# A transformer kernel in which VectorE takes over part of the modulation sums and the retention products are split into high and low parts

## What was changed

Three things change. The scores and the values of all heads become three fp32r products each: ScalarE copies the rotated q and k, the masked scores and the values to high parts (`QK_HI`, `PT_HI`, `VN_HI`), VectorE subtracts to low parts (`QK_LO`, `PT_LO`, `VN_LO`); the scores now wait for `head_low` where they waited for `roped`. A complete chunk of the modulation is transposed in blocks of 32 x 32 and reduced by VectorE (`row_sums`), and TensorE adds the remaining sums over partitions by four matmuls of 4 or 8 columns with a constant `every`, in place of 4 or 8 transposes. And ten chunks instead of twelve are formed in the heads, ten instead of eight later, with the pieces and the sums placed anew.

```diff
-EARLY = 12
+EARLY = 10
+EXTRA_AT = (2, 4, 6, 9, 11, 15, 16, 19)
...
+        def turned_sums(c):
+
+            return (at(3072, 1024) if c < EARLY else at(6144, 1024)), st[:, 32 + 32 * (c % 2):64 + 32 * (c % 2)]
...
+        PT_LO = sb("PT_LO", [P, 6, 256], F32R, arena_at)[:, :, :]
+        QK_LO = sb("QK_LO", [P, 4, 512], F32R, arena_at)[:, :, :]
+        QK_HI = [big_hi[:, 2048 * h:2048 * (h + 1)].rearrange("p (a b) -> p a b", a=4) for h in range(RH)]
+        VN_HI = sb("VN_HI", [P, 4, 512], F32R, arena_at + 4 * 4096)[:, :, :]
+        PT_HI = [big_hi[:, 2048 * h:2048 * h + 1536].rearrange("p (a b) -> p a b", a=6) for h in range(RH)]
+        VN_LO = [big_lo[:, 2048 * h:2048 * (h + 1)].rearrange("p (a b) -> p a b", a=4) for h in range(RH)]
...
                 act.activation(GT[:, 2:4, :], ps[:, a + 2:a + 4, :], ACT.Silu).then_inc(sem["g_read"], 1)
                 ahead(f"g1{h}")
+                act.wait_ge(sem["roped"], h + 1)
+                if h == RH - 1:
+                    act.wait_ge(sem["ada_used"], 2 * EARLY - 1)
+                act.activation(QK_HI[h], QKT, ACT.Copy).then_inc(sem["head_high"], 1)
                 ahead(f"va{h}")
+                act.wait_ge(sem["sc_read"], h + 1)
+                if h == RH - 1:
+                    act.wait_ge(sem["ada_used"], 2 * EARLY - 1)
+                act.activation(PT_HI[h], PT, ACT.Copy).then_inc(sem["head_high"], 1)
                 used(f"vb{h}")
-                act.activation(VN[:, :, :], ps[:, a:a + 4, :], ACT.Copy).then_inc(sem["v_read"], 1)
+                act.activation(VN_HI, ps[:, a:a + 4, :], ACT.Copy).then_inc(sem["head_high"], 1)
                 ahead(f"vb{h}")
 
...
+            dve.tensor_reduce(every[:, :], ident.rearrange("p (q n) -> p n q", q=4), AX.X, ALU.add)
...
@@ -1375,17 +1399,25 @@
                 r = len(rows_of(c))
                 dve.wait_ge(sem["at_full"], s.next("at_full"))
                 bias = cols[:, d * 48 + 4 * n:d * 48 + 4 * n + 4].unsqueeze(2).to_broadcast([P, 4, r])
-                m = mod[:, d, 4 * n:4 * n + 4, 0:r]
-                dve.tensor_reduce(m.rearrange("p j m -> p m j"), ps[:, b:b + r, :].rearrange("p m (j n) -> p m j n", j=4), AX.X, ALU.add)
-                drain()
-                op(m, m, bias, ALU.add).then_inc(sem["mod_ready"], 1)
+                sums = bank(b)[:, 0:4 * r].rearrange("p (m j) -> p j m", m=r)
+                op(mod[:, d, 4 * n:4 * n + 4, 0:r], sums, bias, ALU.add).then_inc(sem["mod_ready"], 1)
+
...
+            def row_sums(c):
+
+                assert s.count("extra") >= c - 1
+                r = len(rows_of(c))
+                turned, sums = turned_sums(c)
+                drain()
+                dve.transpose(turned[:, 0:512 * r], acc_of(c)[0][:, 0:r, :].rearrange("p m n -> p (m n)"))
+                drain()
+                dve.tensor_reduce(sums[:, 0:16 * r], turned[:, 0:512 * r].rearrange("p (g n) -> p g n", n=32), AX.X, ALU.add).then_inc(sem["row_sums"], 1)
+                drain()
 
...
                     i.then_inc(sem["ada_used"], 1)
+                    if ks[-1] == KD - 1:
+                        row_sums(c)
...
+            def value_low(h):
+                drain()
+                dve.wait_ge(sem["head_high"], 3 * h + 3)
+                lo(VN_LO[h], ps[:, head_banks(h)[0]:head_banks(h)[0] + 4, :], VN_HI).then_inc(sem["head_low"], 1)
...
                 ts(T1, dist, 0.0, None, ALU.max)
                 ts(T2, dist, -1.0, 0.0, ALU.mult, ALU.max).then_inc(sem["mask_arg"], 1)
+                if h:
+                    value_low(h - 1)
                 weigh()
                 ahead(f"qa{h}")
-                weigh()
                 if h:
                     value_norm(h - 1)
                 dve.wait_ge(sem["mask_exp"], h + 1)
@@ -1486,11 +1526,6 @@
                 ahead(f"qb{h}")
                 if h:
                     on_lo(h - 1)
-                else:
-                    weigh()
-                    ahead("g00")
-                    mod_sums(b + 2)
-                    weigh()
                 dve.wait_ge(sem["qk_read"], h + 1)
                 op(ROPE[:, 0:2, :], second, rs, ALU.mult)
                 op(ROPE[:, 2:4, :], first, rs, ALU.mult)
@@ -1502,15 +1537,17 @@
                 op(second, second, ROPE[:, 2:4, :], ALU.add).then_inc(sem["roped"], 1)
                 if h:
                     mod_sums(b)
-                    ahead(f"g0{h}")
-                    weigh()
+                ahead(f"g0{h}")
+                weigh()
+                if h:
                     mod_sums(b + 2)
-                    weigh()
-                    ahead(f"g1{h}")
+                weigh()
+                ahead(f"g1{h}")
+                weigh()
+                dve.wait_ge(sem["head_high"], 3 * h + 1)
+                lo(QK_LO, QKT, QK_HI[h]).then_inc(sem["head_low"], 1)
+                if h != 1:
                     mod_sums(b)
-                else:
-                    mod_sums(b)
-                    ahead("g10")
                 ahead(f"va{h}")
                 dve.wait_ge(sem["sc_full"], h + 1)
                 sc = ps[:, b:b + 3, :].rearrange("p b (h n) -> p (b h) n", h=2)
@@ -1519,7 +1556,8 @@
                 i.then_inc(sem["sc_read"], 1)
                 weigh()
                 ahead(f"vb{h}")
-                weigh()
+                dve.wait_ge(sem["head_high"], 3 * h + 2)
+                lo(PT_LO, PT, PT_HI[h])
...
@@ -1607,9 +1645,9 @@
 
             for i in range(14):
                 up(i)
-                if i in (3, 6, 9, 12):
+                if i in EXTRA_AT:
                     mod_sums(4 if i % 2 else 6)
-                weigh(2 if i % 3 == 2 else 3)
+                weigh(4 if i in (4, 9) else 3)
             ahead("d0")
             ahead("d1")
...
 
                 c = s.next("extra") - 1
-                acc, done = acc_of(c)
-                pe.wait_ge(sem["ada_used"], done)
-                for m in rows_of(c):
-                    for j in range(4):
-                        i = turn(bank(b + m)[:, j * P:(j + 1) * P], acc[:, m, j * P:(j + 1) * P])
+                n = 4 * len(rows_of(c))
+                pe.wait_ge(sem["row_sums"], c + 1)
+                for q in range(4):
+                    i = pe.matmul(ps[32 * q:32 * q + 32, b, 0:n], every[:, :], turned_sums(c)[1][:, 0:4 * n].rearrange("p (g q) -> p g q", q=4)[:, :, q], start=True, stop=True)
                 i.then_inc(sem["at_full"], 1)
...
             def values(h):
                 a = head_banks(h)[0]
-                pe.wait_ge(sem["v_read"], h + 1)
-                pe.wait_ge(sem["sc_read"], h + 1)
+                pe.wait_ge(sem["head_low"], 2 * h + 2)
                 for t in range(4):
                     keys = [(0, 0), (1, 1), (2, 2), (3, 3)] if t < 2 else [(4, 2), (5, 3)]
                     for n, (m, j) in enumerate(keys):
-                        i = pe.matmul(bank(a + t), PT[:, m, (t % 2) * P:(t % 2 + 1) * P], VN[:, j, :], start=(n == 0), stop=(n == len(keys) - 1))
+                        c = slice((t % 2) * P, (t % 2 + 1) * P)
+                        pe.matmul(bank(a + t), PT_HI[h][:, m, c], VN_HI[:, j, :], start=(n == 0), stop=False)
+                        pe.matmul(bank(a + t), PT_LO[:, m, c], VN_HI[:, j, :], start=False, stop=False)
+                        i = pe.matmul(bank(a + t), PT_HI[h][:, m, c], VN_LO[h][:, j, :], start=False, stop=(n == len(keys) - 1))
                 i.then_inc(sem["rpv_full"], 1)
 
             def values_turned(h):
...
                 feature(a + 2, f"g1{h}", 0, 0)
-                extra(b + 2)
+                if h:
+                    extra(b + 2)
                 used(feature(a + 3, f"g1{h}", 1, 0))
...
-                extra(b)
+                if h != 1:
+                    extra(b)
                 used(strip(a, f"va{h}", hT, 0, 4, (3,), False, False))
                 strip(a, f"vb{h}", hT, 4, 4, (0,), False, False)
-                pe.wait_ge(sem["roped"], h + 1)
+                pe.wait_ge(sem["head_low"], 2 * h + 1)
                 mod_read()
                 sc = ps[:, b:b + 3, :].rearrange("p b (h n) -> p (b h) n", h=2)
                 for t, (j, q0) in enumerate(((0, 0), (1, 0), (2, 0), (3, 0), (2, 256), (3, 256))):
+                    k, q = slice(j * P, (j + 1) * P), slice(q0, q0 + 256)
                     for c in range(2):
-                        i = pe.matmul(sc[:, t, :], QKT[:, 2 + c, j * P:(j + 1) * P], QKT[:, c, q0:q0 + 256], start=(c == 0), stop=(c == 1))
+                        pe.matmul(sc[:, t, :], QK_HI[h][:, 2 + c, k], QK_HI[h][:, c, q], start=(c == 0), stop=False)
+                        pe.matmul(sc[:, t, :], QK_HI[h][:, 2 + c, k], QK_LO[:, c, q], start=False, stop=False)
+                        i = pe.matmul(sc[:, t, :], QK_LO[:, 2 + c, k], QK_HI[h][:, c, q], start=False, stop=(c == 1))
                 i.then_inc(sem["sc_full"], 1)
```

(51 more changed lines are left out.)

## The computation

```python
s_lat, s_ctx = silu(c), silu(c_ctx)            # two rows of 1024
mod_l = split(s_lat @ ada_w[i] + ada_b[i], 6)  # six vectors of 1024, for each of two layers
mod_c = split(s_ctx @ ada_w[i] + ada_b[i], 6)
h = rms_norm(x) * (1 + mod[1]) + mod[0]
...
# retention, per head (4 heads, key width 256, value width 512), context 256 + latent 256 tokens
att = einsum('bihd,bjhd->bhij', q, k) * decay_mask      # scores
o   = einsum('bhij,bjhv->bihv', att, v) + ...           # values
y   = (group_norm(o) * silu(g)) @ w_out
```

## Baseline

| | before |
|---|---|
| median of 3 runs | 2001.05 us (2000.29 to 2001.33) |
| profiled execution: its time, its span | 2000.79 us, 1999.0 us |
| PE (TensorE matmul) busy | 1969.6 us, 99% |
| DVE (VectorE) busy | 1307.4 us, 65% |
| ACT (ScalarE) busy | 845.2 us, 42% |
| granted TensorE clock, mean share of full speed | 0.998 |
| chain that ended last | PE 88%, DVE 5%, ACT 2%, DVEq 2% |

### Its profile

The page is one execution under the profiler, slowest core; times in us unless marked ns, Lnnn a source line. Parts: engine busy times, 40 slices in busy tenths (PEclk is TensorE's granted clock), DMA queues, the critical chain, the costliest instruction groups (busy, mean ns, idle before and its releaser), DMA issues.

```text
span 1999.0 us, 25463 instructions
## 1 busy us (share of the span) xinstructions
PE 1969.6 (99%) x10289; PEld 1647.0 (82%) x10289; DVE 1307.4 (65%) x1561; ACT 845.2 (42%) x1006; POOL 75.7 (4%) x130
## 2 busy tenths in 40 slices
PE   8999999999999999999999999999999999999998
PEld 6878778788888888877778888898888888988886
DVE  4887978555554453677776655676865677687565
ACT  5332332124232222446665544564544446445442
POOL 0000000000111001000000000000000000000000
PEclk9999999999999999999999999999999999999999
DMA  9544444253644343332156655544665455546552
GB/s 357 198 135 147 147 152 157 93 178 92 205 143 158 111 136 125 116 106 85 64 145 193 195 186 183 173 166 148 229 197 194 159 191 170 174 168 217 195 188 75
DMA packets 251527, 322.36 MB, mean 161 GB/s; under 512 B 10369, under 2 KB 166322, under 8 KB 250642
## 3 DMA queue, kind: packets, MB, share of 16 engines
q1 hardware_dynamic: 235152, 262.77, 40.5%
q0 software_dynamic: 15184, 56.31, 8.3%
q10 hardware_dynamic: 1074, 1.66, 0.2%
HBM read 319.62 MB, written 1.07 MB: 160 GB/s over the span
## 4 chain that ended last, share of the span: by engine, by line
PE 88%; DVE 5%; ACT 2%; DVEq 2%; issue 1%; DMA 1%; ACTq 0%; SPq 0%
PE ps L2374 13%; PE ps L2375 13%; PE ps L2350 6%; PE ps L2922 6%; PE ps L3183 6%; PE ps L2388 5%; PE ps L2384 5%; PE ps L2385 5%; PE ps L2837 4%; PE ps L2298 3%; PE ps L3186 3%; PE ps L2453 2%; PE ps L2928 2%; PE ps L2932 2%; PE ps L2929 2%; PE ps L2840 2%
## 5 line engine op out<-in xcount | busy, mean ns | idle before, releaser
L1277 DVE TENSOR_TENSOR w_lo<-raw,w_hi 128x2048 fp32r<-128x2048 f32 (+1 forms) x236 | 534.6, 2270 | 211.0 <-ACT w_hi L644 210.5
L644 ACT ACTIVATE w_hi<-raw 128x2048 fp32r<-128x2048 f32 (+1 forms) x236 | 446.7, 1897 | 261.8 <-PE ps L2350 164.7
L2374 PE MATMUL ps<-w_hi,big_hi 128*128 128x512 f32 x760 | 298.2, 392 | 1.1 <-DVE big_lo L1762 0.9
L2375 PE MATMUL ps<-w_hi,big_lo 128*128 128x512 f32 x760 | 296.1, 390 | 0.0
L2384 PE MATMUL ps<-hT_hi,w_hi 128*128 128x512 f32 (+1 forms) x512 | 191.7, 379 | 1.0 <-issue 1.0
L2385 PE MATMUL ps<-hT_lo,w_hi 128*128 128x512 f32 (+1 forms) x512 | 190.2, 376 | 0.0
L2374 PEld LDWEIGHTS ps<-w_hi,big_hi 128*128 128x128 f32 x760 | 142.8, 188 | 30.3 <-DVE big_lo L1762 1.1
L2375 PEld LDWEIGHTS ps<-w_hi,big_lo 128*128 128x128 f32 x760 | 142.8, 188 | 28.8 <-issue 0.2
L3183 PE MATMUL ps<-h_both,w_hi 128*128 128x512 f32 x512 | 127.9, 392 | 0.0
L1399 DVE SCALAR_TENSOR_TENSOR raw<-front,const,raw 128x512 f32<-128x512 f32 x168 | 118.8, 748 | 7.0 <-issue 1.3
L2388 PE MATMUL ps<-hT_hi,w_lo 128*128 128x512 f32 (+1 forms) x512 | 119.8, 376 | 0.9 <-DVE w_lo L1277 0.9
(11 more groups left out here) (317 smaller groups left out, 3153.7 us busy)
## 6 DMA issues: line engine op xcount, KB each, us to landing
raw<-ffn_w_in SPq DMA_DIRECT2D x88, 512.0 KB, 5.1
raw<-w_in SPq DMA_DIRECT2D x80, 512.0 KB, 4.6
raw<-w_up SPq DMA_DIRECT2D x64, 512.0 KB, 4.7
raw<-w_down SPq DMA_DIRECT2D x64, 512.0 KB, 4.5
raw<-ret_w_in SPq DMA_DIRECT2D x48, 512.0 KB, 5.5
front<-ada_w POOLq DMA_DIRECT2D x24, 1024.0 KB, 5.5
raw<-ffn_w_out SPq DMA_DIRECT2D x40, 512.0 KB, 4.6
raw<-ada_w POOLq DMA_DIRECT2D x64, 256.0 KB, 4.1
```

Source lines behind the costliest of these rows:

```text
L644: act.activation(SPLIT_HI[PAIR_OF[u]][:, 0:m], raw[:, RAW_OF[u], 0:m], ACT.Copy).then_inc(sem["hi_ready"], 1)
L1277: op(SPLIT_LO[PAIR_OF[u]][:, 0:m], raw[:, RAW_OF[u], 0:m], SPLIT_HI[PAIR_OF[u]][:, 0:m].bitcast(F32), ALU.subtract).then_inc(sem["lo_ready ...
L2374: pe.matmul(out, x[0][:, t * P:(t + 1) * P], w, start=start, stop=False)
L2375: pe.matmul(out, x[1][:, t * P:(t + 1) * P], w, start=False, stop=False)
```

## Forecast, written ahead of the run

TensorE was taken to bound the kernel, busy for 1969.6 of 1999.0 us. About 20 us saved there, against about 5 us of new waiting in the heads, gave 1986 us, range 1979 to 1997.

## Measured

The edit cost 0.84% of the run time.

The changed kernel took 2017.64 us (2017.35 to 2018.15), the kernel before 2001.19 us: 1.0084 of it, 95% interval 1.0072 to 1.0096. It is slower by 16 us.

A forecast was written before the change was run, and what follows sets the result against it.

The forecast's parts named there:

- The savings: On TensorE in the four heads: values, scores and transposes together save about 20 us.
- 9 us from the values: Values in the heads: split products take 8.2 us for 10.46 us in f32, 2.2 us less a head.
- 4 from the scores: Scores in the heads: split products take 4.3 us for 5.34 us in f32, about 4 us less in four heads.
- 7 from the modulation sums: Modulation on TensorE: 128 transposes, about 15 us, become 80 small matmuls, estimated at half, so 7 us less.
- the term for waiting: Scores of each head wait for a split by ScalarE and VectorE: 1 to 2 us a head, about 5 us.
- one or two pieces had left the start of the head: VectorE, start of the head: one or two pieces given back, so the rotation comes sooner, but not before its products.
- The way to a slower time that I named: VectorE falls 6 us behind in every head and delays up-projection weight splits: 30 us lost, 20 gained, 2011 us; slower 0.07.
- VectorE is overloaded in a head as a whole: Rival in the experiments: VectorE has too much to do in a head, so a wait appears whatever the order; no chance given.

## Afterwards

### Why the prediction was wrong

I forecast 1986 us: 20 us saved on TensorE, 5 us of new waiting. The kernel took 2017.64 us against 2001.19 us.

**The main cause: in every head VectorE reaches what the scores need only after a third weighted piece, while TensorE waits.** A weighted piece is the multiply-adds on a part of a modulation chunk. The low part of q and k and the sum of the modulation chunk both stand behind the third one (5.2 to 5.9 us) and, in two of the four heads, behind the row sum that follows it (a transposition and a reduction, 2.5 us). In the last head the low part came 2.0 us later still, because ScalarE's high copy of q and k there waits for that piece. The scores waited 7.9, 4.5, 7.9 and 6.3 us, 26.6 us in all. With these two placed ahead of the piece in the first three heads, at equal work, the kernel took 1993.1 us, and only the last head, left as it was, still waited at its scores (6.3 us).

**The savings were about right.** I forecast 9 us from the values, 4 from the scores and 7 from the modulation sums. With f32 scores, no wait at them, and the rest of the change kept, the kernel took 1985.94 us: 15.3 us less than before, for values and modulation sums together. The values are about 8.8 us of this (two kernels that differ in them alone took 2012.75 and 2003.0 us, and 0.9 us of the difference lies ahead of any values); that leaves about 6.5 us for the modulation part. The rows bear this out roughly: eight transposes of a chunk took 0.79 us and the four small matmuls in their place 0.18, so twelve chunks before less ten after are 7.7 us. The scores give 4.99 less 4.31 us, 0.7 us a head, 2.7 us in all, but only at the full clock; I had read 5.34 us, the end of the last record, where the next product begins after 4.99. Together about 18 us.

**The step that failed is the term for waiting: 1 to 2 us a head, 5 us in all; it measured 26.6 us.** My own rows gave more: VectorE had 4 us to spare in the third head (261.4 to 265.3 us), and I listed 5.9 us for a piece, 2.4 us for a row sum and a subtraction, which I left without a price (it took 2.3 us), less 2.4 us for two reductions. That is 8.2 us on 4 us of slack. I took most of the difference off because one or two pieces had left the start of the head. In the third head that gave nothing back. VectorE stood idle for 3.9 us ahead of the rotation, for products of TensorE, and for another 2.9 us behind it (247.1 to 249.95 us), for a high part from ScalarE, which had itself waited 2.65 us for TensorE. The rotation ended about 25.4 us before TensorE was ready for the scores, in either kernel (239.85 to 265.27 us, 247.0 to 272.4 us). In the first head it did come sooner, 25.4 us ahead of that point where it had been 7.5, but there the pieces that had stood ahead of it now stood behind it, and the stretch from the rotation to the end of what the scores need grew from 3.7 to 33.3 us. I also counted one row sum in this stretch; the first and the third head have two. In the third head VectorE took 21.6 us from the end of the rotation to the end of what the scores need before (239.85 to 261.4) and 33.1 us after (247.0 to 280.1): 11.5 us more on 4 us of slack, and TensorE waited 7.9 us.

**A term was missing: the clock.** TensorE, idle for 4.5 to 7.9 us, ran most of the scores that followed at 1.2 GHz. They took 6.1, 6.75, 6.9 and 6.2 us, at the full clock 4.3 us each: 8.7 us more. With the wait filled by matmuls that compute nothing used the kernel took 2010.58 us, 7.1 us less, with the first head's scores no earlier (101.35 for 101.21 us). The Trainium skill, "TensorE: Matmul & The Clock Gate", section "Loop structure matters more than you think", warns of a loop in which TensorE stands idle in a long wait for a DMA and the matmul behind it runs cold. The trace agrees, here with a wait for VectorE: a mean clock of 0.59 to 0.68 in these stages against 1.00 ahead of them.

The sum closes: 26.6 us of waiting at the scores, 8.7 us of lower clock and 0.5 us of waiting at the values, less 18 us saved, is 17.8 us; the spans differ by 17.4 us.

**Both gates count.** With the scores put back to f32, so that no low part of q and k exists, the kernel still took 2003.0 us: the scores waited 13.0 us for the modulation sum. With the sum alone moved ahead of the piece it took 1985.94 us. The low part is a gate of its own as well: the second head has no such sum at this place and waited 4.5 us for the low part, and not at all with f32 scores.

**The way to a slower time that I named was half right**: VectorE fell 4.5 to 7.9 us behind at the scores of every head. It did not delay the up projections, where the two traces run level, 17.1 us apart at the first and 17.6 us at the second block. That VectorE is overloaded in a head as a whole, so that a wait appears in any order, is refuted by the two kernels that kept its work and altered the order alone: 24.5 us less with low part and sum ahead of the piece, 17.1 us less with f32 scores and the sum ahead of it. About 3 us of the first came back as waits at the values, so some of that load is real.

### What to carry to other kernels

Where a busy engine waits for a slower helper, add up the helper's work between the last input that it cannot have sooner and the result that is waited for; work taken away ahead of that input helps only as far as the input itself comes sooner. Count every semaphore in front of the waiting instruction, and put the results that it needs ahead of work that nobody waits for. A wait on TensorE of the length seen here, 4.5 to 7.9 us, is paid twice, once as idle time and once at the lower clock.

### What the hardware showed

A split product can be slower than what it replaces, if a wait precedes it: three fp32r products per f32 product took 4.3 us a head at the full clock against 4.99 us in f32, but 6.1 to 6.9 us when they started at the lower one. The wait does this, not the splitting: f32 scores behind a wait of 5.3 to 5.7 us took 6.5 to 7.6 us.

After a shorter wait the lower clock came in one case and not in another. The f32 scores of the last head waited 2.01 us for the modulation sum in the kernel with scores and values in f32, and 1.98 us in the kernel with the scores alone in f32; the products behind the first wait took 6.75 us at a mean clock of 0.75, those behind the second 5.07 us at 1.00:

```profile
361.42 7.11 PE L2525 MATMUL ps<-arena 128*128 128x256 f32 x24 [2.01 <-DVE mod L1395]
356.86 5.42 PE L2536 MATMUL ps<-arena 128*128 128x256 f32 x24 [1.98 <-DVE mod L1399]
```

The 32 x 32 transposition of 128 x 1024 f32 on VectorE took 1.25 us, about the reduction over the same elements (1.22 us).
